# A fixed head start for the opening's work in a list scheduler, and forty refining passes

## The chip, the cores and the metric

The kernel runs as one program on the 8 cores of one Trainium2 chip. Each core has TensorE (matmuls), VectorE, ScalarE, GpSimd and SyncE, which in this kernel only issues transfers (SP's queue; GpSimd issues the others). The metric is the time on the device, in microseconds, of the slowest core. The cores do not exchange data: each takes one of 4 batches and one half of its 4096 tokens.

## The reference

One layer of a flow-matching backbone: a modulated RMS norm, one input projection that is split into q, k, v, pooling channels and gates, windowed attention beside a pooling mixer, a gated merge, an output projection, and a modulated SwiGLU. Cut to what matters:

```python
mod_x = silu(c) @ mod_w + mod_b                  # 6 shifts/scales/gates per batch
mod_c = silu(c_ctx) @ mod_w + mod_b              # the same for context tokens
hc = modulate(rms_norm(ctx, norm1_g), csh1, csc1)
kc, vc = heads(hc @ w_in[:, K and V columns])    # kc is normed per head
h = modulate(rms_norm(x, norm1_g), sh1, sc1)
proj = h @ w_in                                  # q 1024 | k 256 | v 256 | pool 512 | gates 2048
q = rope(rms_norm(q)); k = rope(rms_norm(k))     # rotary by grid row and column
attn = window_attention(q, k, v, kc, vc, sink)   # +-128 tokens and all 256 context keys
mix = (ga * (attn @ w_attn_proj) + gp * (pool(u) @ w_pool_proj)) @ w_out
x = x + g1 * mix
x = x + g2 * ((silu(a) * b) @ w_down)            # a, b = halves of modulate(rms_norm(x)) @ w_up
```

## The kernel before, in words

A core holds 2048 own tokens, 256 halo tokens and 256 context tokens, feature-major: 8 tiles of 128 features by tokens. The own tokens go in four chunks of 512 (0 to 3), the halo is chunk 4. Weights come in as float32 and are cast to bf16, by GpSimd's transfers or, for the first modulation blocks (`m1f0` to `m1f7`, 1 MB each, by SP's queue), by ScalarE or VectorE into `m1b`.

The opening does the following. Constants `fcon` (modulation bias, norm gains, c, sinks, gate bias) and rotary factors `ropf` are loaded, and x of chunk 0 into `xsta`. `n0` is its norm: squares (`sqn`, L501 on ScalarE or L502 on VectorE), eight matmuls with ones (L510), a root (L515, L517), and eight multiplications (L522). For each block `fb` of 128 features, `mod_block` casts `m1f` (L434 ScalarE, L435 VectorE) and multiplies it with silu(c) (`csil`, L481) in sixteen tiny matmuls (L545); `mod_cols` makes shift and scale columns on VectorE (L550, L553, L556); `n0.mod` modulates the chunk (L529 ScalarE, L531 VectorE) into `hall`; `kv_block` accumulates that block's part of k and v (L578, L582). Then come the context norm (`xstc`, `hcT`), the query weights `wq`, the q and k pairs (`q_pair` L755, `k_pair`, with squares L682, rotary products L688 into `pvb` and `pta`, helper matmuls L706, sums L719), the copies of v into `Vaug`, and the rotary tables (`make_rope`, L429) that the products need. The context tokens' tile lies where `m1f1` lay, so its transfer waits for that block's cast; the next x chunk needs `xsta` free, which is when all eight blocks are modulated.

After that 32 attention units (4 early ones for two kv pairs each, then two per query block) run, each with scores (L838), exponentials (L851), masks (L856), value products (L884), and between their steps "fill" work: norms and projections of the other chunks, the second half of the modulation (`m2w`, 16 blocks in a ring of three tiles, L1105), pooling, and from the ninth unit on the gates and merges (L1046). Behind them stand the output projection (L1249) and the SwiGLU (L1320, L1334).

No queue order is written out by hand. `build_program` records operations in program order with their reads, writes and a cost each. An operation with `alts` may run on either of two engines. `Trk.schedule` then plans. `forward` is a list scheduler in modelled time: at each step it takes, of what is ready, the operation with the lowest priority number, and for an operation with alternatives the engine where it comes first. Its first plan uses program order as priority. `backward` runs that plan in reverse and gives each operation the length of work behind it, its tail; the next `forward` uses minus the tail as priority. PASSES times this goes round, and the plan with the earliest modelled end is kept. That plan's order becomes each engine's instruction order, with semaphore waits where data crosses engines. The functions the change touches are here:

Of the kernel before, what the change touches and what calls it, by code (L numbers as in the profile page):

```python
# [27 lines left out]
ABIAS = 20  # L28
TABPEN = 90
TABWAIT = 10  # L30
PASSES = 12
SHARE = 1.6


# [13 lines left out]
class Trk:  # L48
# [3 lines left out]
    def __init__(self, nc):  # L52
        self.nc = nc
        self.ops = []
        self.groups = []
        self.open = {}
        self.state = {}
        self.by_tile = {}
        self.sem_handles = {}
        self.tiles = []  # L60
        self.olds = {}
        self.dead = set()
        self.order = {e: [] for e in self.ENG}
        self.finals = []
        self.prio = []
        self.bias = 0

    def tile(self, off, shape, dtype, name):
        esz = 4 if dtype == F32 else 2
# [28 lines left out]
    def op(self, eng, fn, reads=(), writes=(), dma=None, inc=True, cost=None, alts=None, nbytes=0, tab=None, sb=False):  # L98
        if alts is not None:
            eng = None  # L100
        o = Op(len(self.ops), eng, fn, dma, inc, self.COST[eng] if cost is None and eng else cost, alts, nbytes)
        if dma is not None and eng == "pool":
            o.cost = 0.9
        o.tab = tab
        o.sb = sb
        self.ops.append(o)
        deps = o.deps
        for k in reads:
            st = self._st(k, deps)
            if st["w"] is not None:  # L110
                deps.add(st["w"])
            if k[0] == "ps":
                deps.update(st["r"])
        for k in writes:
            st = self._st(k, deps)
            if st["w"] is not None:
                deps.add(st["w"])
            deps.update(st["r"])
        deps.discard(o.idx)
        for k in reads:  # L120
            self.state[k]["r"].append(o.idx)
        for k in writes:
            st = self.state[k]
            st["w"] = o.idx
            st["r"] = []
        g = self.open.pop(eng, None) if eng else None
        if g is None:
            g = len(self.groups)
            self.groups.append([])
            self.prio.append(g + self.bias)  # L130
        self.groups[g].append(o)
        o.grp = g
        if not inc:
            self.open[eng] = g
        return o
# [118 lines left out]
    def schedule(self):  # L254
        assert not self.open
        ng = len(self.groups)
        preds = [set() for _ in range(ng)]
        succ = [[] for _ in range(ng)]
# [10 lines left out]
        best = cur = self.forward(preds, succ, self.prio, TABPEN)  # L269
        for _ in range(PASSES):  # L270
            tail = self.backward(preds, succ, *cur[2:])
            cur = self.forward(preds, succ, [-x for x in tail], TABWAIT)
            if cur[0] < best[0]:
                best = cur
        glob = []
# [67 lines left out]
def build_program():  # L343
    nc = bass.Bass("TRN2", target_bir_lowering=False)
    T = Trk(nc)
# [78 lines left out]
    def dma(eng, out_ap, in_ap, key, semname, after=()):  # L424
        T.op(eng, lambda e: e.dma_start(out=out_ap, in_=in_ap), reads=list(after), writes=[key], dma=semname,  # L425
             nbytes=4 * int(np.prod(in_ap.shape)))
# [43 lines left out]
        dma("sp", m1f[i][:].rearrange("p a b c -> p (a b c)"), mod1d[fb], ("m1f%d" % i,), "m1f%d" % i)  # L470


    dma("sp", fcon[:], fcond, ("fcon",), "fcon")
    dma("sp", ropf[:], ropefd, ("ropf",), "ropf")
    load_x(0, "a")
# [10 lines left out]
    T.op("dve", lambda e: e.memset(Vaug[:, :, :, 64:66], 1.0), writes=[("Vaug", "ones")])  # L486
    T.op("dve", lambda e: e.memset(Vcaug[:, :, :, 64:66], 1.0), writes=[("Vcaug", "ones")])

    nrm = dict(sq=sqn, q="sqn", rs=rs[0], r="rs0")

    class Norm:
# [94 lines left out]
    norm_front(n0)  # L586
    for k in range(8):
        n0.hat(k)
    make_rope(0)
    for fb in range(8):  # L590
        mod_block(fb)
        mod_cols(fb)
# [5 lines left out]
    load_x(1, "b", ("wq0",))  # L598
    dma("pool", flat(wq[1][:]), wqd[1], ("wq1",), "wq1", after=[("xsth", "x")])
    make_rope(4)  # L600
    make_rope(1)


    bank = dict(fb=0, s=0, p=0, tl=0, lo=5)
# [938 lines left out]
```

How the kernel before makes its waits and increments, by code:

```python
    def replay(self, eng, e):  # L322
        for o in self.order[eng]:
            if o.fn is None:
                for s, v in o.waits:
                    e.wait_ge(self.sem(s), v)
                continue
            if o.waits and o.dma is None:
                attach, rest = o.waits[0], o.waits[1:]
            else:
                attach, rest = None, o.waits
            for s, v in rest:
                e.wait_ge(self.sem(s), v)
            ins = o.fn(e)
            if attach is not None:
                ins._wait_ge(self.sem(attach[0]), attach[1])
            if o.dma is not None:
                ins.then_inc(self.sem(o.dma), 16)
            elif o.inc:
                ins.then_inc(self.sem(eng), 1)
```

## Time and profile before

| | |
|---|---|
| median of the runs shown | 1055.45 us (lowest 1054.94) |
| the profiled execution | 1056.16 us |
| its span on the slowest core, core 0 | 1054.6 us |
| spans of the eight cores | 1046.4 to 1054.6 us |
| instructions on that core | 15129 |
| TensorE busy | 989.3 us, 94% |
| VectorE, ScalarE, GpSimd busy | 514.4, 476.7, 211.7 us |
| read from HBM | 135.14 MB |

The median is that of whole runs; the profile is one execution, with the slowest core's engines laid out in time. Times within it count from the span's start. Busy shares are averages over stages that differ: the opening is spent mostly on transfers, the middle on attention, the rest on dense matmuls. The clock shown is the share of full speed that TensorE was granted; its two levels are 1.2 and 2.4 GHz.

### The profile page before, as it was taken

Reading aid. Unit: us, or ns where it says so; the run is one execution under the profiler, and the core shown is the slowest. Engines: PE = TensorE matmul, PEld = TensorE weight load, DVE = VectorE, ACT = ScalarE, POOL = GpSimd, SP = SyncE. Lnnn points to the kernel's source line nnn. Section 1 sums busy time; section 2 is a strip of 40 time slices with the busy share of each in tenths; the row PEclk is TensorE's granted clock in tenths of the full one; section 3 lists DMA queues with packets and bytes.
Section 4 is the critical chain, followed back from the end, with each engine's and each line's share of the span. In section 5 each row is a group of like instructions: output and inputs, shape, how many; then the busy total and the mean of one; then the engine's idle time right before and its main releaser. Section 6 shows DMA issues by size and latency. Waiting matters only on the chain.

```text
span 1054.6 us, 15129 instructions; the slowest of 8 cores (1046.4 to 1054.6 us)
## 1 busy us (share of the span) xinstructions
PE 989.3 (94%) x6206; PEld 465.1 (44%) x6206; DVE 514.4 (49%) x925; ACT 476.7 (45%) x639; POOL 211.7 (20%) x239
## 2 busy tenths in 40 slices
PE   1577897999999999999999999999999999999998
PEld 0334453544444444455444444444444444444443
DVE  3489977776656656553247642124322135321244
ACT  2478876687988788663228841110011100111100
POOL 0231433655334547211210000000000000000000
PEclk9689988999999999999999999999999999999999
DMA  9986746733444547903760034220042220022034
GB/s 233 297 244 149 121 74 108 124 57 58 75 63 60 89 62 110 171 1 69 260 170 1 1 72 78 40 41 0 10 83 39 40 40 1 3 38 41 1 145 174
DMA packets 24502, 90.80 MB, mean 86 GB/s; under 512 B 2672, under 2 KB 3568, under 8 KB 20976
## 3 DMA queue, kind: packets, MB, share of 16 engines
q0 software_dynamic: 16416, 53.71, 30.9%
q1 hardware_dynamic: 8016, 36.11, 9.7%
q8 instruction: 49, 0.80, 0.3%
q14 instruction: 21, 0.17, 0.1%
HBM read 135.14 MB, written 8.39 MB: 136 GB/s over the span
## 4 chain that ended last, share of the span: by engine, by line
PE 86%; DMA 6%; DVE 5%; ACT 2%; issue 1%; POOL 0%; SPq 0%; DVEq 0%; POOLq 0%
PE psall L1320 29%; PE psall L1046 18%; PE psall L1334 14%; PE psall L1249 5%; PE psall L650 5%; PE psall L838 4%; PE psall L884 4%; PE psall L941 3%; DMA m1f<-mod 2%; DMA xstc<-ctxT 2%; DVE pT L856 1%; DMA m2w<-mod 1%; PE psall L779 1%; PE psall L898 1%; ACT pT L851 1%
## 5 line engine op out<-in xcount | busy, mean ns | idle before, releaser
L1320 PE MATMUL psall<-h2T,wu 128*128 128x512 bf16 x1408 | 304.7, 379 | 0.0
L1320 PEld LDWEIGHTS psall<-h2T,wu 128*128 128x128 bf16 x1408 | 137.8, 98 | 166.1
L1323 ACT ACTIVATE sil<-psall 128x512 f32<-128x512 f32 x88 | 52.5, 597 | 338.6 <-PE psall L1320 338.5
L1324 DVE TENSOR_TENSOR actT<-psall,sil 128x512 bf16<-128x512 f32 x88 | 60.9, 692 | 234.3 <-PE psall L1320 228.4
L851 ACT ACTIVATE pT<-psall 128x1024 bf16<-128x1024 f32 x160 | 158.0, 1023 | 18.8 <-PE psall L838 17.8
L1334 PE MATMUL psall<-actT,wd 128*128 128x512 bf16 x704 | 152.4, 379 | 0.0
L1337 DVE SCALAR_TENSOR_TENSOR xacc<-psall,dotc,xacc 128x512 f32<-128x512 f32 x96 | 72.1, 751 | 80.1 <-PE psall L1334 80.1
L1334 PEld LDWEIGHTS psall<-actT,wd 128*128 128x128 bf16 x704 | 68.9, 98 | 83.0
L1046 PE MATMUL psall<-hall,rg 128*128 128x512 bf16 x320 | 75.6, 379 | 0.6 <-ACT csc L1068 0.6
L425 POOL DMA_DIRECT2D wu<-w_up_p x22 | 11.8, 534 | 282.6 <-PE psall L1320 280.4
L856 DVE TENSOR_TENSOR pT<-pT,cmt 128x1024 bf16<-128x1024 bf16 x64 | 59.6, 932 | 15.8 <-ACT pT L851 15.6
L650 PE MATMUL psall<-hall,wq 128*128 128x512 bf16 x224 | 54.7, 388 | 0.5 <-ACT sroot L634 0.4
L425 POOL DMA_DIRECT2D rg<-w_c x60 | 33.7, 562 | 90.3 <-PE psall L1046 28.8
L884 PEld LDWEIGHTS psall<-Vaug,pT 128*128 128x128 bf16 x768 | 41.3, 98 | 23.6 <-issue 8.4
L884 PE MATMUL psall<-Vaug,pT 128*128 128x65 bf16 x768 | 46.0, 194 | 4.1 <-DVE Otok L891 4.1
L429 POOL TENSOR_TENSOR hall<-csc,csc 128x512 bf16<-128x512 f32 x24 | 30.5, 1272 | 87.7 <-DVE rdt L888 47.5
L1046 PE MATMUL psall<-hall,cw 128*128 128x512 bf16 x192 | 45.4, 379 | 0.0
L1046 PEld LDWEIGHTS psall<-hall,rg 128*128 128x128 bf16 x320 | 30.0, 98 | 34.5 <-issue 2.0
L884 PE MATMUL psall<-Vcaug,pT 128*128 128x65 bf16 x512 | 43.6, 193 | 0.0
L1249 PE MATMUL psall<-hall,wo 128*128 128x512 bf16 x192 | 43.4, 379 | 0.0
L1083 DVE SCALAR_TENSOR_TENSOR csc<-csc,psall 128x512 f32<-128x512 f32 x32 | 22.0, 687 | 41.8 <-PE psall L1046 41.2
L429 POOL TENSOR_TENSOR qT<-ta,sroot 128x512 bf16<-128x512 f32 x27 | 36.2, 1340 | 19.9 <-DVE ta L639 11.8
(186 smaller groups left out, 1274.7 us busy)
## 6 DMA issues: line engine op xcount, KB each, us to landing
rg<-w_c POOLq DMA_DIRECT2D x60, 256.0 KB, 4.0
wu<-w_up_p POOLq DMA_DIRECT2D x22, 512.0 KB, 5.0
m1f<-mod SPq DMA_DIRECT2D x8, 1024.0 KB, 30.0
m2w<-mod POOLq DMA_DIRECT2D x16, 512.0 KB, 7.0
xacc<-xT SPq DMA_DIRECT2D x4, 2048.0 KB, 8.6
out<-xacc SPq DMA_DIRECT2D x32, 256.0 KB, 2.1
cw<-w_c POOLq DMA_DIRECT2D x6, 768.0 KB, 19.8
xsta<-xT SPq DMA_DIRECT2D x2, 2048.0 KB, 12.1
```

The lines of the kernel that those rows point to most:

```text
L429: f = lambda e: e.tensor_tensor(out=out, in0=in0, in1=in1, op=op)
L650: T.op("pe", lambda e, j=j: e.matmul(ps[pb][:, :n], lhsT=wt[:, j, c0:c0 + 128], rhs=src(j), start=(j == 0), stop=(j == 7)), reads=[wtk, sk ...
L851: T.op("act", lambda e: e.activation(out=pT[pslot][:].rearrange("p a b -> p (a b)"), in_=psall[:, sp * 1024:(sp + 1) * 1024], func=AF.Exp, ...
L856: T.op("dve", lambda e: e.tensor_tensor(out=pv8, in0=pv8, in1=masks[:, mi:mi + 1, :].to_broadcast([128, 8, 128]), op=ALU.mult), reads=[pk, ...
L884: T.op("pe", lambda e, rhs=rhs, sl=sl, ki=ki, r=r: e.matmul(ps[ob][:, r * 65:(r + 1) * 65], lhsT=pT[sl][:, hf, r * 128:(r + 1) * 128], rhs ...
L1046: T.op("pe", lambda e, k=k: e.matmul(ps[b], lhsT=lf(k), rhs=rf(k), start=(k == 0), stop=(k == nk - 1)), reads=wkk + kf(k), writes=[PS(b)], ...
L1249: T.op("pe", lambda e, k=k, mt=mt: e.matmul(ps[b], lhsT=wo[:, k, j * 128:(j + 1) * 128], rhs=mt, start=(k == 0), stop=(k == 7)), reads=[(" ...
L1320: T.op("pe", lambda e, k=k, ab=ab: e.matmul(ps[bs + ab], lhsT=wu[us][:, ab, k, :], rhs=h2T[:, k, cc * 512:(cc + 1) * 512], start=(k == 0), ...
L1323: T.op("act", lambda e: e.activation(out=sil[si][:], in_=ps[bs], func=AF.Silu), reads=[PS(bs)], writes=[slk], tab="si")
L1324: T.op("dve", lambda e: e.tensor_tensor(out=actT[:, fi, cc * 512:(cc + 1) * 512], in0=ps[bs + 1], in1=sil[si][:], op=ALU.mult), reads=[PS( ...
L1334: T.op("pe", lambda e, fi=fi: e.matmul(ps[b], lhsT=wd[ws][:, fi, j * 128:(j + 1) * 128], rhs=actT[:, fi, cc * 512:(cc + 1) * 512], start=( ...
L1337: T.op("dve", lambda e: e.scalar_tensor_tensor(out=xacc[cc][:, j, :], in0=ps[b], scalar=dotc[:, 3, j:j + 1], in1=xacc[cc][:, j, :], op0=AL ...
```

## The change

A set `first` collects the groups (an operation, or a run of matmuls planned as one) recorded while `lead` is true. In each of the later passes these groups get the priority g - 1e6, which puts them ahead of all others in program order among themselves; the very first plan is as before. `lead` is true for the two small loads, the load of x chunk 0, the eight modulation blocks' loads, the head-and-mask constants `cmt`, the key/value weights, silu, the sinks' exponentials, the small constants, and the tables of `make_rope(0)`. `make_rope(0)` and `make_rope(1)` are recorded here now, and no longer further down. PASSES goes from 12 to 40. No operation is added, removed or resized; alternatives may go to other engines.

```diff
-PASSES = 12
+PASSES = 40
...
+        self.first = set()
+        self.lead = False
...
             self.prio.append(g + self.bias)
+            if self.lead:
+                self.first.add(g)
...
             tail = self.backward(preds, succ, *cur[2:])
-            cur = self.forward(preds, succ, [-x for x in tail], TABWAIT)
+            cur = self.forward(preds, succ, [g - 1e6 if g in self.first else -x for g, x in enumerate(tail)], TABWAIT)
...
+    T.lead = True
     dma("sp", fcon[:], fcond, ("fcon",), "fcon")
     dma("sp", ropf[:], ropefd, ("ropf",), "ropf")
     load_x(0, "a")
...
     T.op("dve", lambda e: e.memset(Vcaug[:, :, :, 64:66], 1.0), writes=[("Vcaug", "ones")])
+    make_rope(0)
+    T.lead = False
+    make_rope(1)
...
     for k in range(8):
         n0.hat(k)
-    make_rope(0)
     for fb in range(8):
...
     make_rope(4)
-    make_rope(1)
```

The new lines shift those below them by 4 to 8: L502 of before is L510, L435 is L439, L556 is L564.

SP's queue in the opening, before: the loads of x (`xsta`), of the blocks `m1f0` to `m1f7`, of constants and rotary factors, and of the context tokens.

```order
L425 DMA xsta_47_85<-xT 128x4096
L425 DMA m1f0_13_55<-mod1 128x2048
L425 DMA m1f1_14_56<-mod1 128x2048
L425 DMA m1f2_15_57<-mod1 128x2048
L425 DMA fcon_3_45<-fcon 128x186
L425 DMA m1f3_16_58<-mod1 128x2048
L425 DMA m1f4_17_59<-mod1 128x2048
L425 DMA m1f6_19_61<-mod1 128x2048
L425 DMA m1f5_18_60<-mod1 128x2048
L425 DMA m1f7_20_62<-mod1 128x2048
L425 DMA ropf_25_67<-rope_f 128x200
L425 DMA xstc_49_87<-ctxT 128x2048
```

And now:

```order
L429 DMA fcon_3_45<-fcon 128x186
L429 DMA ropf_25_67<-rope_f 128x200
L429 DMA xsta_47_85<-xT 128x4096
L429 DMA m1f0_13_55<-mod1 128x2048
L429 DMA m1f1_14_56<-mod1 128x2048
L429 DMA m1f2_15_57<-mod1 128x2048
L429 DMA m1f3_16_58<-mod1 128x2048
L429 DMA m1f4_17_59<-mod1 128x2048
L429 DMA m1f5_18_60<-mod1 128x2048
L429 DMA m1f6_19_61<-mod1 128x2048
L429 DMA m1f7_20_62<-mod1 128x2048
L429 DMA xstc_49_87<-ctxT 128x2048
```

The two small loads moved to the front, and blocks 5 and 6 changed places. On GpSimd the order was key/value weights, `cmt`, the query weights `wq0` (which wait for block 6's columns), then seven table operations; now it is `cmt`, key/value weights, seven table operations, `wq0`. An eighth table operation is VectorE's, in both.

VectorE around the last modulation block and the context norm, before:

```order
L435 CAST m1b1_22_64<-m1f7_20_62 128x2048
L553 SCALAR_TENSOR_TENSOR modab_8_50<-psall,fcon_3_45 128x2
L556 TENSOR_SCALAR modab_8_50<-modab_8_50,fcon_3_45 128x2
L550 TENSOR_TENSOR modab_8_50<-psall,fcon_3_45 128x2
L429 TENSOR_TENSOR rope4_53_91<-ropf_25_67 128x128
L553 SCALAR_TENSOR_TENSOR modab_8_50<-psall,fcon_3_45 128x2
L502 TENSOR_TENSOR sqn_23_65<-xstc_49_87 128x2x256 x2
L556 TENSOR_SCALAR modab_8_50<-modab_8_50,fcon_3_45 128x2
L915 COPY hal_26_68<-hall_27_69 128x8x8
L435 CAST Vaug_35_73<-psall 128x8x64
L522 TENSOR_TENSOR xstc_49_87<-xstc_49_87,rs0_24_66 128x256 x3
L688 SCALAR_TENSOR_TENSOR pvb0_40_78<-psall,fcon_3_45,rope0_52_90 128x1024
```

And now:

```order
L558 TENSOR_TENSOR modab_8_50<-psall,fcon_3_45 128x2
L561 SCALAR_TENSOR_TENSOR modab_8_50<-psall,fcon_3_45 128x2
L510 TENSOR_TENSOR sqn_23_65<-xstc_49_87 128x2x256
L564 TENSOR_SCALAR modab_8_50<-modab_8_50,fcon_3_45 128x2
L539 TENSOR_SCALAR hall_27_69<-xsta_47_85,modab_8_50 128x512
L921 COPY hal_26_68<-hall_27_69 128x8x8
L439 CAST Vaug_35_73<-psall 128x8x64 x2
L530 TENSOR_TENSOR xstc_49_87<-xstc_49_87,rs0_24_66 128x256
L694 SCALAR_TENSOR_TENSOR pvb0_40_78<-psall,fcon_3_45,rope0_52_90 128x1024
```

VectorE has none of the casts of `m1f` any more (it had four of the eight; ScalarE now has all) and modulates all eight blocks of chunk 0 (`hall` from `xsta`; it did two). Of the four context squares it has one, not two. Two copies of v stand here, not one.

TensorE at the same place, before:

```order
L510 MATMUL psall<-sqn_23_65,ones_2_44 128x256 x8
L578 MATMUL psall<-hall_27_69,wkv_51_89 128x512 x2
L582 MATMUL psall<-wkv_51_89,hall_27_69 128x256 x4
L706 MATMUL psall<-psq0_39_77,cmt_1_43 128x512 x2
L755 MATMUL psall<-hall_27_69,wq0_37_75 128x512 x16
L706 MATMUL psall<-pvb0_40_78,cmt_1_43 128x512 x2
```

And now:

```order
L518 MATMUL psall<-sqn_23_65,ones_2_44 128x256 x8
L586 MATMUL psall<-hall_27_69,wkv_51_89 128x512 x2
L590 MATMUL psall<-wkv_51_89,hall_27_69 128x256 x4
L712 MATMUL psall<-psq0_39_77,cmt_1_43 128x512 x2
L712 MATMUL psall<-pvb0_40_78,cmt_1_43 128x512 x2
L761 MATMUL psall<-hall_27_69,wq0_37_75 128x512 x24
```

The matmul on the rotary product `pvb0` stands ahead of the query projections now. Counted over the whole program (before, then now): ScalarE's casts of v 7 and 4, of pooling weights 4 and 2; VectorE's 2 and 5, 4 and 6. VectorE's modulations of the halo 2 and 4, of chunks 2 and 3 together 6 and 3. From within the third block of gate matmuls (L1046) to the end TensorE's rows are the same in both.

## Rows read from the trace of the kernel before

**Rows 1.** The page: busy time by engine, and the granted clock in 40 slices.
```profile
PE 989.3 (94%) x6206; PEld 465.1 (44%) x6206; DVE 514.4 (49%) x925; ACT 476.7 (45%) x639; POOL 211.7 (20%) x239
...
PEclk9689988999999999999999999999999999999999
```

**Rows 2.** Windows of core 0: stretch, length, busy by engine, clock, transfer share, GB/s.
```profile
0.00:60.00 60.00, 24.70 (x210) 13.09 (x211) 26.26 (x57) 26.19 (x31) 8.84 (x14) 0.80 0.92 258
50.00:55.00 5.00, 4.46 (x23) 2.29 (x21) 3.25 (x4) 2.65 (x5) 3.13 (x3) 0.72 0.53 100
100.00:200.00 100.00, 88.23 (x886) 46.97 (x884) 78.20 (x161) 72.96 (x111) 42.07 (x46) 0.91 0.64 107
165.00:170.00 5.00, 1.59 (x22) 0.73 (x20) 2.72 (x8) 2.62 (x4) 1.79 (x2) 0.88 1.06 161
170.00:175.00 5.00, 5.00 (x20) 1.60 (x19) 2.19 (x5) 2.67 (x4) 2.03 (x2) 0.50 1.01 170
200.00:1055.00 855.00, 846.66 (x4936) 389.43 (x4935) 373.44 (x654) 344.14 (x449) 149.57 (x170) 1.00 0.33 65
```

**Rows 3.** The chain that ended last, in order of time: start, length, what.
```profile
26.84 23.23 DMA xstc<-ctxT
```

**Rows 4.** VectorE's timeline: start, length, instruction, count, idle before it and releaser.
```profile
45.93 1.23 DVE L435 CAST m1b<-m1f 128x2048 bf16<-128x2048 f32 x1 [0.96 <-DMA m1f<-mod]
...
50.09 2.14 DVE L502 TENSOR_TENSOR sqn<-xstc 128x512 bf16<-128x512 f32 x2 [0.80 <-DMA xstc<-ctxT]
...
55.13 0.69 DVE L435 CAST Vaug<-psall 128x512 bf16<-128x512 f32 x1 [0.92 <-PE psall L582]
...
80.91 3.49 DVE L502 TENSOR_TENSOR sqm<-xsta 128x1024 bf16<-128x1024 f32 x3
```

**Rows 5.** The cores: span and mean granted clock.
```profile
core 0: 1054.6 us, clock 0.976
core 1: 1046.4 us, clock 0.989
```

**Rows 6.** A window of core 1, columns as in rows 2.
```profile
165.00:170.00 5.00, 4.90 (x56) 2.59 (x56) 4.42 (x9) 4.29 (x7) 1.79 (x2) 1.00 1.02 151
```

**Rows 7.** ScalarE's timeline.
```profile
29.66 0.22 ACT L481 ACTIVATE csil<-fcon 128x16 bf16<-128x16 f32 x1 [4.50 <-DMA fcon<-fcon]
...
42.24 1.89 ACT L434 ACTIVATE m1b<-m1f 128x2048 bf16<-128x2048 f32 x1
```

**Rows 8.** The context tokens' tile: shortest, median, longest (ns), first and last start.
```profile
L501 ACT ACTIVATE sqn<-xstc x2: 614/622/630, 50.1 to 50.6; 128x512 bf16<-128x512 f32 x2
L502 DVE TENSOR_TENSOR sqn<-xstc x2: 693/1112/1532, 50.1 to 50.7; 128x512 bf16<-128x512 f32 x2
```

**Rows 9.** TensorE's timeline.
```profile
52.29 1.27 PE L510 MATMUL psall<-sqn,ones 128*128 128x256 bf16 x8
...
54.06 0.60 PE L578 MATMUL psall<-hall,wkv 128*128 128x512 bf16 x2 [0.50 <-ACT hall L529]
...
56.73 3.62 PE L755 MATMUL psall<-hall,wq 128*128 128x512 bf16 x16
...
134.41 3.62 PE L650 MATMUL psall<-hall,wkv 128*128 128x512 bf16 x8
```

**Rows 10.** GpSimd's timeline.
```profile
43.83 0.53 POOL L425 DMA_DIRECT2D wq<-w_q  x1 [41.07 <-DVE modab L556]
46.23 6.90 POOL L429 TENSOR_TENSOR rope<-ropf 128x512 f32<-128x512 f32 x7 [1.87 <-DMA ropf<-rope_f]
```

**Rows 11.** The constants' tile: the column step that ends each block.
```profile
L556 DVE TENSOR_SCALAR modab<-modab,fcon x8: 219/225/1002, 32.2 to 52.2; 128x2 f32<-128x2 f32 x8
```

**Rows 12.** Lines kept apart by form, 0 to 200 us: busy us, mean ns, idle before.
```profile
L531 DVE TENSOR_SCALAR hall<-xsta,modab 128x512 bf16<-128x512 f32 x5 | 2.8, 555 | 0.0
...
L851 ACT ACTIVATE pT<-psall 128x1024 bf16<-128x1024 f32 x37 | 37.6, 1027 | 0.5 <-PE psall L884 0.5
```

**Rows 13.** Transfers issued from 0 to 45 us: count, KB, us to landing.
```profile
wq<-w_q POOLq DMA_DIRECT2D x1, 1024.0 KB, 11.1
```

## The prediction

> **What bounds the kernel now.** I read the page first, then the cores, then TensorE's busy time stretch by stretch, and last the engines' own timelines in the opening. The page says that TensorE is busy for 94% of the span, and that its granted clock is below full only in the first seven or so of 40 slices [rows 1]. The stretches show where the rest is lost: from 200 us to the end TensorE is busy 846.7 of 855 us at full clock, from 100 to 200 us it is busy 88.2 of 100 at 0.91, and ahead of 60 us only 24.7 of 60 [rows 2]. So nothing behind 200 us can give more than 8.3 us, and whatever this change moves has to move the moment at which the long full stretch begins. From within TensorE's third block of gate matmuls on, the two orders hold the same rows on TensorE to the end, so from there on the kernels differ only by a shift.
>
> Before 50 us the wire is the bound. The context tokens are asked for at 26.84 us and land 23.23 us later, at 50.07, behind all modulation blocks in the same queue [rows 3]; the last modulation block lands just before its cast at 45.93 [rows 4]. Both wait for the same bytes in both kernels. From 55 to about 200 us VectorE and ScalarE are the bound, with the wire second: between 100 and 200 us VectorE is busy 78.2 and ScalarE 73.0 of 100 us [rows 2].
>
> One more thing is to be seen before any sum: core 0 ends 8.2 us behind core 1 with the same program [rows 5]. Between 165 and 170 us core 0's TensorE was busy 1.59 us of 5 and then ran 5 us at a granted clock of 0.50, its 1.2 GHz level; core 1's was busy 4.90 of 5 at 1.00 [rows 2, 6]. A stall in the middle costs twice, once as idle time and once at half clock.
>
> **The change, part by part.**
>
> *Constants, rotary factors, silu and exp.* The constants are now the first transfer, not the fifth, so silu no longer waits until 29.66 us [rows 7], and the modulation matmuls can follow each block from the first on. What that is worth is read from what comes last: each block still waits for its own transfer, and a cast and its matmuls fit between two blocks. Worth 0. It costs 0 too: x now lies behind 193 KB of small rows, and were even 5 us lost there, x's norm would end near 30 us and the blocks still to come would cover it. If that cover is gone, x's norm is late next.
>
> *All eight modulation casts on ScalarE.* Its cast takes 1.89 us, VectorE's 1.23; the seventh and eighth cast began 3.7 us apart, at 42.24 and 45.93 [rows 4, 7]. The last block is cast by 47.9 us, and all but the last step of its columns is done before the context tokens land at 50.07. Worth 0; if blocks came closer than 1.9 us, the casts would be late next.
>
> *The last block and the context norm.* Here the path runs. Before, VectorE squared two context slices (0.69 and 1.53 us [rows 8]) and then did the last scale column; ScalarE modulated, and TensorE's last key/value block began at 54.06 [rows 9]; VectorE's copy of it begins at 55.13 [rows 4]. Beside the squares GpSimd was building rotary tables, until 53.1 us [rows 10], and the column step took up to 1.00 us where its median is 0.225 [rows 11]. In the changed order the tables are long made: VectorE squares one slice (0.69), does the column (0.22) and modulates itself (0.56 [rows 12]), ready at 51.6. But ScalarE now squares three slices, 3 x 0.62 = 1.87 us [rows 8], so the norm's eight matmuls, which stand ahead of the last block on TensorE, start at 51.95 and take 1.27 us [rows 9], to 53.2. With 1.05 us for the block, VectorE's copy can begin at 54.25, not 55.13. **Gain 0.9 us.** Bounds: 0 (the tokens land later) and 2.6 (the whole 54.06 - 51.6 and its wait goes).
>
> *One copy of V moves from ScalarE to VectorE right there*, 0.69 us [rows 4]. The rotary product stands behind it, and TensorE's matmul on that product now stands ahead of the query projection that it stood behind. Of the 0.9 I give back 0.5 (bounds 0 and 0.69; nearer the upper, since VectorE had no gap there).
>
> *The SP and GpSimd queues.* Block 6 is now seventh, not sixth, and the query weights wait for its columns. They were issued at 43.83 [rows 10]; the seventh block was cast from 42.24 to 44.13 [rows 7], and with sixteen tiny matmuls and three VectorE steps behind it (an estimate of 1.2 us) the issue comes at 45.3, 1.5 us later. They took 11.1 us to land [rows 13], at 54.9; their first matmul ran at 56.73 [rows 9]. Now that matmul can run only from about 57, behind the rotary product, and the weights land at 56.4: costed at 0 with 0.6 us of cover, bound +0.9 (second rival). The seven table operations leave 46 to 53 us on GpSimd; nothing waited for them but the context squares, counted above. The next loads of x are issued when the last block is modulated, 2.4 us sooner, while the transfer engines are half idle (0.53 of 50 to 55 us [rows 2]); VectorE, not the wire, takes them up, so 0, bounded by the 2.4.
>
> *What the later passes made of 55 to 200 us.* Counted over the whole program, VectorE has five more casts out of PSUM (three of V, two of pooling weights), two more narrow modulations and three fewer wide ones. With 0.69 for a cast [rows 4], 0.56 for a wide modulation [rows 12] and some 0.4 (an estimate) for a narrow one, 3.45 + 0.8 - 1.7, that is +2.5 us on VectorE and nearly as much less on ScalarE, where VectorE is idle for 22 of 100 us. I cost it at 0: those 22 us hide it; bounds +2.5 and -2.5 (it is relief for ScalarE, busy 73 of 100). Three exponentials of 1.03 us [rows 12] now stand ahead of ScalarE's modulations of the second chunk, and one square where three, 3.49 us, stood ahead of VectorE's norm [rows 4]; TensorE gets scores and value products to do meanwhile. 0, within 3 us either way.
>
> **Sum.** The profiled execution took 1056.16 us (span 1054.6). 1056.16 - 0.9 + 0.5 = 1055.8. It lies 0.7 above the median of the runs shown, 1055.45, so for the median: **1055.0 us**.
>
> *A rule beside the row.* Of two equal squares the one took 0.69 us and the other, with GpSimd's tables under way, 1.53 [rows 8, 10]. The Trainium skill, page "SBUF — State Buffer", section "SBUF: two separate sides", says more than that a shared port slows both: whichever of the two engines starts first holds it for its whole instruction and the other is fully blocked. [...]
>
> **The rivals.**
>
> 1. *Two queues share the wire in turn.* From 43.83 to 50 us the query weights (GpSimd's queue) and the last block and context tokens (SP's) are in flight together; once the latter are in, the rate falls to 100 GB/s over 50 to 55 us [rows 2]. If both queues get equal turns, weights issued 1.5 us later leave half of 1.5 us to the other queue: the tokens land 0.75 us sooner, and so does all behind them: 1055.0 - 0.75 = 1054.3. The Trainium skill, page "DMA: Bandwidth & Descriptors", section "Queues, rings and completion order", describes such a turn, packet by packet. For it: the two were in flight together for 6 us. Against: one landing, with nothing to compare it to.
>
> 2. *The late query weights become the wait.* Place: TensorE's first query projection. It decides when they land behind 57.0 us. At worst the x load, 2.4 us sooner, takes half of the wire from them for 2.4 us: 56.4 + 1.2 = 57.6, 0.9 behind the 56.73 of before, and the gain is gone: 1055.45 + 0.9 = 1056.3.
>
> 3. *VectorE's added work and one more half-clock stretch (slower than before).* Place: 100 to 200 us. If the 2.5 us lie on VectorE's path, TensorE waits for them, and one group at half clock costs 1.8 us (eight matmuls took 3.62 us at 134.41, sixteen the same 3.62 at 56.73 [rows 9]). 1055.0 + 2.5 + 1.8 = 1059.3. It decides from the point where VectorE's gaps in that stretch are used up. For it: VectorE is the busier of the two. Against: TensorE waits for ScalarE too, which is relieved.
>
> 4. *The middle stalls shrink.* If the new order does on the slowest core what chance did on core 1, the time is 8.2 us less, 1046.8; half of it, 1050.9. For it: the stall at 165 us came on one core and not on the other, so a little in order or timing decides it. Against: the modulation weights of the second half, which TensorE reads there, stand in much the same places of its order.
>
> 5. *The change does next to nothing*: the wire fixes the opening, and later passes only permute. 1055.45, inside my own case.
>
> **How the numbers follow.** My case with the fifth rival 0.38 (1053.5 to 1056.5), the first 0.10, the second 0.14, the third 0.18, the fourth 0.20. Predicted is the likeliest, 1055.0. The range takes in the third with its spread, up to 1060.0, and the fourth down to 1048.5; about 0.08 is left out at either side. Two per cent, about what a measurement of this kernel can tell from no change, is 21 us. For faster by that, a third of the 65 us in which TensorE is idle [rows 1] would have to go, and 35 of them lie ahead of 60 us [rows 2], where the wire rules: 0.01. For slower by that, four mechanisms like the third: 0.02. Within: 0.97.
>
> **What would show it.** In the changed profile: silu at a few us; the context tokens landing at 50 us, give or take 1; the last key/value block ended near 54.25; GpSimd empty between its tables and the query weights at about 45.3; the first query projection near 57. TensorE's busy time and clock between 100 and 200 us tell the middle. I am wrong in the opening if the tokens land more than 1 us away, and wrong in the middle if TensorE's lost time between 60 and 200 us changes by more than 3 us on the core that sets the time.

## The result, and the profile after

The changed kernel took **1060.28 us** (median of 7 runs), the kernel before 1055.45 on the same chip: ratio **1.0042**, 95% interval 1.0028 to 1.0057. The ratio leaves out two of the seven runs of each kernel, which took 1118 to 1193 us (in the changed kernel's two, one die's cores had a lower granted clock), so it is not the quotient of the medians. Run again (the eighth experiment) the changed kernel gave 1.0037, 1.0024 to 1.0050. That is well inside 2%, but it is a loss of some 4 to 5 us, and I had forecast a gain of 0.5. 1060.28 also lies just above my range.

The cores first. Of the changed kernel, span and granted clock:

```profile
core 0: 1058.7 us, clock 0.974
core 1: 1045.9 us, clock 0.984
core 2: 1049.0 us, clock 0.982
core 3: 1056.1 us, clock 0.973
core 4: 1057.6 us, clock 0.985
core 5: 1050.7 us, clock 0.981
core 6: 1047.1 us, clock 0.993
core 7: 1055.4 us, clock 0.973
```

They fall into two groups, four at 1045.9 to 1050.7 and four at 1055.4 to 1058.7. Core 1 is where it was [rows 5]; core 0 is 4.1 us later. So the question is what cores 0, 3, 4 and 7 have in common. In the trace it is their first query projection: it begins at 59.6 to 60.4 us on these four and at 54.7 to 57.1 on the others. What stays equal comes first: windows of core 0 (columns as in rows 2).

```profile
100.00:200.00 100.00, 89.48 (x891) 48.14 (x890) 81.44 (x167) 76.44 (x115) 37.64 (x41) 0.93 0.61 106
200.00:1055.00 855.00, 849.61 (x4964) 391.19 (x4962) 373.67 (x657) 344.29 (x452) 155.55 (x177) 1.00 0.33 66
```

Against [rows 2] TensorE is busier in both stretches, not idler: it does 28 more matmuls between 200 and 1055 us (4964 against 4936), so it was behind by then. At 100 us it was behind by 34 (0 to 60 us: 196 against 210, 60 to 100 us: 161 against 181): against core 0 of the kernel before, the time was lost before 100 us. The opening itself went as hoped, on VectorE of core 0:

```profile
52.64 1.29 DVE L439 CAST Vaug<-psall 128x512 bf16<-128x512 f32 x2 [2.24 <-PE psall L590]
```

The V copies begin at 52.64, 2.5 us before the 55.13 of [rows 4]. And yet the first query projection is later. TensorE of core 0, and then of core 1 (start, length, instruction, count, idle before it and releaser):

```profile
55.52 0.60 PE L712 MATMUL psall<-pvb,cmt 128*128 128x512 bf16 x2 [1.12 <-DVE pvb L694]
60.37 1.89 PE L761 MATMUL psall<-hall,wq 128*128 128x512 bf16 x4 [4.25 <-DMA wq<-w_q]
```

```profile
54.27 0.61 PE L712 MATMUL psall<-pvb,cmt 128*128 128x512 bf16 x2 [1.11 <-DVE pvb L694]
54.72 5.34 PE L761 MATMUL psall<-hall,wq 128*128 128x512 bf16 x24
```

Core 0 is ready at 56.1 and waits 4.25 us for the query weights (wq0); in the kernel before it began at 56.73 [rows 9]. Core 1 doesn't wait. After its wait core 0's TensorE runs at the 0.50 level, 1.2 GHz, and again from 80 to 90 us:

```profile
60.00:65.00 5.00, 4.63 (x11) 1.65 (x12) 0.13 (x1) 0.00 (x0) 2.33 (x1) 0.50 0.94 279
...
80.00:90.00 10.00, 7.21 (x24) 1.98 (x23) 8.76 (x17) 8.84 (x13) 1.70 (x2) 0.50 0.95 199
```

In the kernel before both stretches ran at 1.00, with 24 and 34 matmuls for the 11 and 24 here.

The chain of waits on core 0, up to that projection (start, length, what), says where the weights lost their time (behind it ScalarE's row for the cast at its head, block 6's):

```profile
43.45 1.92 ACT m1b L438
...
45.51 1.20 POOL rope L433 x4
46.71 0.49 issue
47.20 13.12 DMA wq<-w_q
```

```profile
43.45 1.91 ACT L438 ACTIVATE m1b<-m1f 128x2048 bf16<-128x2048 f32 x1 [2.67 <-DMA m1f<-mod]
```

Two things: wq0 is issued at 47.20 (before: 43.83 [rows 10]), and takes 13.12 us to land (before: 11.1 [rows 13]). GpSimd's timeline shows what stood ahead of the issue:

```profile
45.51 1.47 POOL L433 TENSOR_TENSOR rope<-ropf 128x128 f32<-128x128 f32 x4 [37.35 <-ACT m1b L438]
47.20 0.59 POOL L429 DMA_DIRECT2D wq<-w_q  x1 [0.23 <-issue]
```

The last four of the seven rotary tables write a tile that lies over block 6's weights, so they wait for that block's cast (GpSimd had been idle for 37.35 us), and the issue stands behind them. SyncE's queue of core 0 shows what joined wq0 on the wire:

```profile
50.27 0.33 SPq L429 DMA_DIRECT2D xsta<-xT  x1
60.40 0.33 SPq L429 DMA_DIRECT2D xsth<-xT  x1
60.77 0.44 SPq L429 DMA_DIRECT2D xstb<-xT  x1
87.39 0.33 SPq L429 DMA_DIRECT2D xstd<-xT  x1
```

xsta is the third chunk of x, 2 MB, first squared near 90. It goes out when the last block of chunk 0 is modulated, and as that gained time, so did this load: 50.27 in place of 54.12. The transfers of core 0 by queue, from 50 to 54 us and then from 54 to 60 (software is GpSimd's queue, here wq0 alone; hardware is SyncE's, here xsta alone; packets, MB, share of 16 engines):

```profile
q0 software_dynamic: 84, 0.69, 105.1%
```

```profile
q1 hardware_dynamic: 64, 1.05, 59.8%
q0 software_dynamic: 49, 0.28, 36.5%
```

Alone, wq0 moves 0.69 MB in 4 us. Once xsta's packets come (1.05 MB in 64 packets, 16 KB each) wq0's last 0.28 MB take 6 us. On core 1, with wq0 issued at 45.64, it landed after 8.6 us, nearly done when xsta's packets came. By the packets of the eight cores, 0.15 to 0.25 MB of wq0 were still to be moved on cores 0, 3, 4 and 7 when xsta's first packet came, and at most 0.05 MB on the others. In the kernel before wq0 took 10.5 to 11.8 us on all eight cores and had landed 2.2 us after xsta's issue (mean); when xsta's first packet came there, 0.9 to 2.4 us behind its issue, wq0 had at most 0.07 MB left, and on four cores nothing: the two barely met.

### The profile page after: what moved, and what is told of

The parts are those of the page before. It is cut to its first block, busy times and chain, and to the rows that moved or that the text cites. A ratio compares the mean times of both kernels' runs of the same rounds, so it can differ in the third digit from the quotient of the medians.

```text
span 1058.7 us, 15122 instructions; the slowest of 8 cores (1045.9 to 1058.7 us)
## 1 busy us (share of the span) xinstructions
PE 994.4 (94%) x6206; PEld 465.9 (44%) x6206; DVE 509.4 (48%) x930; ACT 477.8 (45%) x633; POOL 211.6 (20%) x239
## 4 chain that ended last, share of the span: by engine, by line
PE 86%; DMA 6%; DVE 4%; ACT 2%; issue 1%; SPq 0%; POOL 0%; DVEq 0%; POOLq 0%; ACTq 0%
PE psall L1326 29%; PE psall L1052 18%; PE psall L1340 14%; PE psall L1255 5%; PE psall L656 5%; PE psall L844 4%; DMA m1f<-mod 3%; PE psall L890 3%; PE psall L947 3%; DMA m2w<-mod 2%; PE psall L785 1%; DMA wq<-w_q 1%; DVE pT L862 1%; PE psall L761 1%; ACT pT L857 1%; PE psall L518 1%
## 5 line engine op out<-in xcount | busy, mean ns | idle before, releaser
L656 PE MATMUL psall<-hall,wq 128*128 128x512 bf16 x224 | 54.5, 388 | 1.3 <-ACT sroot L640 1.1
L890 PE MATMUL psall<-Vcaug,pT 128*128 128x65 bf16 x512 | 43.2, 193 | 0.0
L433 POOL TENSOR_TENSOR qT<-ta,sroot 128x512 bf16<-128x512 f32 x28 | 37.8, 1352 | 23.4 <-DVE ta L645 12.4
```

What stands on the lines that cost most here:

```text
L433: f = lambda e: e.tensor_tensor(out=out, in0=in0, in1=in1, op=op)
L656: T.op("pe", lambda e, j=j: e.matmul(ps[pb][:, :n], lhsT=wt[:, j, c0:c0 + 128], rhs=src(j), start=(j == 0), stop=(j == 7)), reads=[wtk, sk ...
L890: T.op("pe", lambda e, rhs=rhs, sl=sl, ki=ki, r=r: e.matmul(ps[ob][:, r * 65:(r + 1) * 65], lhsT=pT[sl][:, hf, r * 128:(r + 1) * 128], rhs ...
```

## The experiments

Four theories. **A**: the loss is the late wq0. **B**: it is the order in the middle (60 to 200 us). **C**, a sharper A: two loads meet, xsta against wq0's end. **D**: xsta is better late whatever else happens. In all the edits but the fourth the computed plan is kept and only named groups are moved in it (in the third, sixth, seventh, tenth and eleventh wq0 also waits for another operation), so that all other rows stay. The kernel before was run beside each: runs 1 to 4 on one chip (1057.1 us), 5 to 8 and 9 to 12 in two sessions on another (1055.9 and 1057.8 us), so the ratios are what to compare.

Measured: us, the mean over the eight cores of each trace (landing is taken from SyncE's issue of xsth, which waits for wq0):

```
kernel                     ratio (95%)              wq0 issued, took    V copy   query proj.  span
before                     1                        43.7   11.0         54.1     55.7         1051.2
after                      1.0042 (1.0028-1.0057)   46.6   11.1         52.8     58.0         1052.6
1 rope4 behind wq0         1.0029 (1.0012-1.0045)   46.9   11.6         53.6     58.8         1052.8
2 xsta behind              0.9981 (0.9964-0.9999)   46.9    9.6         53.1     57.1         1051.1
3 wq0 a block earlier      1.0023 (1.0002-1.0044)   43.0   11.9         56.1     59.6         1054.3
4 forty passes, no head    0.9992 (0.9969-1.0014)   43.7   11.4         54.6     57.7         1051.7
5 before, xsta behind      1.0009 (0.9987-1.0031)   43.8   11.2         54.5     56.2         1051.0
6 before, wq0 late         1.0136 (1.0117-1.0156)   52.7   14.9         54.4     67.7         1064.2
7 wq0 at block 6's landing 1.0019 (1.0007-1.0031)   43.2   11.7         54.5     58.0         1052.5
8 after again              1.0037 (1.0024-1.0050)   46.9   11.9         53.4     59.0         1053.6
9 last block moved ahead   0.9983 (0.9957-1.0010)   47.8    9.8         52.6     57.6         1053.1
10 7 and 9 together        0.9999 (0.9979-1.0019)   44.4   11.7         53.0     56.2         1051.7
11 6 with xsta behind      1.0078 (1.0064-1.0092)   53.0    9.2         54.5     62.2         1059.8
12 1 and 2 together        0.9998 (0.9989-1.0007)   47.7    9.2         53.8     57.6         1051.8
```

**1. The four rope4 instructions behind wq0.**

```
+        order = self.shift(order, ["rope4"], ["wq0"])
```

(`order` is the computed plan, `best[1]`; `shift` puts the groups of the first list directly behind the last group of the second.)

> The changed kernel with one move: GpSimd's four instructions for the second halo table (rope4), which stood ahead of the issue of the first query weights (wq0), stand right behind it. All other engines keep every row. Theory A (the loss is the late query weights): wq0 is then issued on core 0 at about 46 us in place of 47.2, the query projections start some 1.2 us earlier than 60.4, and the time falls by about 1 us, to 1059 (ratio to the kernel before 1.003). Theory B (the loss lies in the order of the middle, 60 to 200 us): no difference from the changed kernel, 1.0042 of the kernel before.

1.0029, and wq0 issued no sooner (46.95 on core 0): with the tables gone it waits for the columns of block 6 itself. The four tables stood in front of the issue, but waited for the same block, and cost nothing that the trace shows. Of A's two halves this one is small.

**2. The third chunk's x behind xsth and xstb.**

```
+        order = self.shift(order, ["x2"], ["xstb"])      # x2: the issue of xsta's second load
```

> The changed kernel with one move on SyncE's queue: the load of the third chunk of x (2 MB into xsta, needed only near 100 us) stands behind the loads xsth and xstb, so that wq0 has the wire for itself; all else is kept. Theory A with the shared wire as its larger half: wq0 is still issued at 47.2 on core 0 but lands some 2.5 to 3 us sooner, the query projections start at about 57.5, and the late cores (0, 3, 4, 7) end 3 us earlier: 1057 (ratio 1.0015); cores 1, 2, 5, 6, where the two loads did not meet, are unchanged. Theory A with the late issue alone: nothing changes (1.0042). Theory B: nothing changes. Against it: the third chunk's load comes some 8 us later and could be late in its turn, then the first squares of that chunk would wait for a DMA.

0.9981: one row moved on SyncE's queue takes off the whole loss. Against the changed kernel's 1.0042 that is 6 thousandths (against the first run's 1.0029, on the same chip, 5), and the middle is word for word the changed kernel's, so B falls. SyncE's queue of core 0:

```profile
54.92 0.33 SPq L439 DMA_DIRECT2D xsth<-xT  x1
55.30 0.43 SPq L439 DMA_DIRECT2D xstb<-xT  x1
55.83 0.38 SPq L439 DMA_DIRECT2D xsta<-xT  x1
82.71 0.33 SPq L439 DMA_DIRECT2D xstd<-xT  x1
```

xsth, which waits for wq0, goes out at 54.92 in place of 60.40, with wq0 issued at 46.69: 8.2 us in place of 13.1. xstb and xstd behind it go out 5 us sooner, too. In this trace the cores lie between 1049.5 and 1053.1 us. Over all runs that the ratio counts the slowest core is at 1053.8 us in the mean and the fastest at 1047.9, where the changed kernel has 1058.2 and 1047.8: the move takes 4.4 us from the slowest core and nothing from the fastest. A spread of some 6 us stays, and the kernel before has one of 7.6.

Even without xsta beside it wq0 did not always take 8.2 us: on three cores 8.2 to 8.9, on five 9.9 to 10.8, and on four of those five the projection still waits for it, 0.6 to 1.8 us. What slows it there no run shows. On core 4 its packets filled the transfer engines from 50 to 53 us as on core 0 (100.8% of their time on both), but moved 0.42 MB where core 0's moved 0.63. My expectation that cores 1, 2, 5 and 6 would be left unchanged was wrong by name: which cores are late changes from run to run (0, 3, 4, 7 in the first trace; 0, 2, 5, 6, 7 in the eighth run's).

The move has a second effect, since xsth and xstb now go ahead of 2 MB. That this is not what helps is seen in the fifth run, where the same move gives nothing, and in the eighth, where no core waits for either load.

**3. wq0 one block earlier** (with moves 1 and 2).

```
+        self.groups[self.marks["wq0"][0]][0].deps = {self.groups[self.marks["modab5"][0]][0].idx}
```

> The changed kernel with wq0 issued one block earlier (it waits for the columns of block 5 in place of block 6), the four rope4 instructions behind it and the third chunk's x behind xstb; TensorE, VectorE and ScalarE keep every row. Theory A: wq0 is issued at about 43 us, as in the kernel before or sooner, lands by 54 to 55, and the query projections start when the V copies let them, at about 54.5 on every core, 2 us before the kernel before: the time is 1052 to 1054 (ratio 0.998). Theory B (middle): still 1059 to 1060. Risk: wq0's packets beside the last blocks' weights delay those, each us of it then comes off the gain.

1.0023, not the gain that I expected. wq0 landed at 55.0, but the projections began at 59.6. The risk that I named was the wrong one: the last blocks' weights came in time (cast at 45.37 on core 0), it was the context tokens behind them that wq0 pushed back, to 51.7 on core 0 and 53.3 on core 4. The chain of core 0:

```profile
28.11 23.62 DMA xstc<-ctxT
51.73 0.02 issue
51.76 0.64 ACT sqn L521
52.40 0.05 issue
52.44 1.98 PE psall L530 x8
54.42 0.85 PE psall L598 x2
55.27 0.52 PE psall L602 x4
```

TensorE's norm sums (L530) stand ahead of chunk 0's last key/value matmuls (L598, L602), so late context tokens make late V copies.

**4. Forty passes without the head start.**

```
-PASSES = 12
+PASSES = 40
```

> The kernel before with 40 backward passes and no head start (the changed kernel's order of instructions is the same word for word with 12 passes as with 40, so the passes alone do nothing there; without the head start they choose another order from about 90 us on and leave the opening as it was). Theory A: the opening and wq0 are those of the kernel before, so what it differs by is the middle's order alone: within 3 us of 1055.5, either sign (ratio 0.998 to 1.003). Theory B (forty passes' order in the middle costs): slower, about 1.004.

0.9992: the passes cost nothing. One part of the expectation was wrong: this order leaves the kernel before's from about 50 us on, not from 90. TensorE's first query projection now stands behind the second product of the key pair, as in the changed kernel, and so begins at 57.7 in place of 55.7; the time doesn't show it. So 2 us of a late first projection can be made good, if only its order and not its weights are late. In the changed kernel the number of passes played no part at all: with 12 in place of 40 it is the same program.

**5 and 6. The kernel before, with one half of the trouble each.**

```
5: +        order = self.shift(order, ["x2"], ["xstb"])
6: +        order = self.shift(order, ["wq0"], ["modab7"])
   +        self.groups[self.marks["wq0"][0]][0].deps = {self.groups[self.marks["modab7"][0]][0].idx}
```

> The kernel before with the move of the second run alone: the third chunk's x (xsta) behind xsth and xstb on SyncE's queue, all else kept. Theory C (the loss is two loads meeting: the third chunk's x enters the wire while wq0 is still landing): in the kernel before on core 0 wq0 was issued at 43.83 and had landed by 54.95, and xsta was issued only at 54.12, so they hardly meet there and the move gives nothing: ratio 0.999 to 1.001. Theory D (the third chunk's load is better late whatever else happens): about 0.996, as much as the second run gained on the changed kernel.

> The kernel before with wq0 alone late: it is issued behind the columns of block 7 in place of block 6, at about 48 us in place of 43.8 on core 0, and stands behind GpSimd's table work; everything on TensorE, VectorE, ScalarE and SyncE's queue keeps its row. Theory C: wq0 then lands at about 60, having shared the wire with the third chunk's x from 54 us on; the query projections start at about 60.5 in place of 56.7, and the time is 3 to 4.5 us over the kernel before: ratio 1.003 to 1.0043. Theory B (the loss of the changed kernel lies in its middle): wq0's place costs nothing, 1.000.

The fifth: 1.0009 (0.9987 to 1.0031), no difference, and D's 0.996 lies outside. Where wq0 and xsta don't meet, moving xsta gives nothing: D falls. The sixth: the sign of A and C, and three times the size: 1.0136. I had the issue at 48, but all seven tables were now ahead of it and it came at 53.83 on core 0, a microsecond behind xsta:

```profile
47.02 4.94 POOL rope L440 x6
51.96 0.89 issue
52.85 0.98 POOL rope L440
53.83 15.12 DMA wq<-w_q
```

With 2 MB of xsta beside it from its first packet on, wq0 takes 15.12 us.

**7. wq0 when block 6's weights have landed** (with moves 1 and 2).

```
+        self.groups[self.marks["wq0"][0]][0].deps = {self.groups[self.marks["land6"][0]][0].idx}
```

> The changed kernel with the second run's move (xsta behind xsth and xstb), the four rope4 instructions behind wq0, and wq0 issued as soon as block 6's weights have landed rather than when their columns are made; TensorE, VectorE and ScalarE keep every row. wq0 is issued at about 43.8 us in place of 46.7 to 47.2, its first packets use the wire between 46 and 49 that the second run left half empty, and it lands by 53. Theory C: the query projections start when the V copies let them, 55 to 57.5, at most 1.5 us before the second run's: ratio 0.997 (0.9965 to 0.999). Against it: in the third run, with wq0 issued at 43 behind block 5, the context rows landed at 53.3 on core 4 in place of 48 to 50, the V copies came late, and the projections started at 61.5: if the context rows still land behind wq0 here, the ratio is 1.001 or more.

1.0019: the case against it came. wq0 went out at 43.2 and landed at 55.0, and the context tokens landed later: at 50.2 in the mean of the cores in place of the second run's 48.8, with the V copies at 54.5 in place of 53.1.

**8. The changed kernel again.**

> The changed kernel itself again, on this chip, so that the others stand beside it: all theories 1.0042 of the kernel before (1.0028 to 1.0057). On the cores whose query projections start at 59.5 or later the span should again be the longest.

1.0037, and this run holds the cleanest comparison, since both groups ran side by side. Cores 0, 2, 5, 6, 7: wq0 took 12.4 to 14.7 us, projections from 59.4 to 61.6, spans 1055.4 to 1058.3. Cores 1, 3, 4: 8.8 to 10.3 us, 56.3 to 57.4, spans 1045.5 to 1049.3. A projection 3.5 us late is an end 9 us late. Where it grows is seen by setting core 5 beside core 3. Two windows (60 to 70, 80 to 90 us), of core 5 and then of core 3:

```profile
60.00:70.00 10.00, 9.86 (x34) 3.96 (x35) 3.02 (x5) 3.74 (x6) 2.83 (x1) 0.72 1.00 326
80.00:90.00 10.00, 6.84 (x22) 1.84 (x22) 8.99 (x17) 8.70 (x13) 1.85 (x2) 0.50 1.03 174
```

```profile
60.00:70.00 10.00, 10.00 (x63) 6.01 (x61) 7.31 (x9) 7.43 (x12) 5.36 (x2) 0.99 0.98 316
80.00:90.00 10.00, 8.69 (x65) 4.30 (x63) 9.14 (x20) 9.33 (x15) 0.00 (x0) 0.80 0.88 202
```

TensorE of core 5 had been idle for 3.5 us and does 34 matmuls in 60 to 70 us, at a mean clock of 0.72; core 3 does 63 at 0.99. Between 80 and 90 us core 5 is at the 0.50 level throughout, and core 3 is back at 0.99 from 84 us. Two later groups of the same matmuls, of core 5 and then of core 3:

```profile
116.25 3.63 PE L656 MATMUL psall<-hall,wq 128*128 128x512 bf16 x16 [0.39 <-ACT sroot L640]
...
190.52 3.63 PE L656 MATMUL psall<-hall,wkv 128*128 128x512 bf16 x16
```

```profile
109.90 3.63 PE L656 MATMUL psall<-hall,wq 128*128 128x512 bf16 x16 [0.39 <-ACT sroot L640]
...
181.59 3.63 PE L656 MATMUL psall<-hall,wkv 128*128 128x512 bf16 x16
```

So core 5 is 3.4 us behind core 3 at the projections (60.14 against 56.72), 6.4 at 110 us and 8.9 at 180, and no more later. The first growth falls ahead of 100 us, in and around the two stretches above. The second falls between 150 and 180 us, where the five late cores ran at 0.89 to 0.94 from 155 to 185 us and the three others at 1.00; from 92 to 200 us the late ones' TensorE waits 2.1 to 4.2 us for the modulation weights (`m2w`), the others' 0.7 to 1.0. The loads behind wq0 in SyncE's queue (xsth, xstb) go out 5.2 us later on core 5 (60.16 against 55.00), but they are not the reason: between 60 and 92 us no engine of any core waits for them (core 5's first square of xsth starts at 73.1 us, of xstb at 80.2). That these stretches are the growth is read from the trace; no run changed the clock by itself. Nor is the tie strict: core 0 of the first run began its projections at 60.99 us and ended at 1052.9.

On one chip, with the twelfth run below as the mended kernel, the eighth gives 1.0037 (1.0024 to 1.0050) against 0.9998 (0.9989 to 1.0007).

**9 and 10. Chunk 0's last block ahead of the context's norm** (9 with moves 1 and 2; 10 also with the seventh's).

```
+        order = self.shift(order, ["modab7", "kv7"], ["scale7"])
+        order = self.shift(order, ["cnorm"], ["psq0"])
+        order = self.shift(order, ["chat0"], ["pvb0"])
```

> The changed kernel with the third chunk's x behind xsth and xstb (the second run's move), the rope4 instructions behind wq0, and the last of chunk 0 taken out from behind the context rows: block 7's third column instruction, its scale and shift and its six key and value matmuls stand ahead of the context's squares and norm sums, the first square of the key pair ahead of the context's root, and the first product of the key pair ahead of the context's first multiplication. In the second run the V copies began at 53.1 on core 0, behind the norm sums, and the query projections at 57.0, 2 us after wq0 had landed (54.9). Expected: V copies at about 51, query projections at about 55.0 to 55.5, held by wq0; mean span 2 us under the second run's, ratio 0.996 (0.994 to 0.998). Against it: the context's norm comes 1 us later, and if that is what the next waits end on, the ratio stays at 0.998.

> The same, with wq0 issued as soon as block 6's weights have landed, as in the seventh run. There the context rows landed at 50.8 in place of 48.4, and took the last block and the V copies with them to 55.2; with the last block ahead of them that chain is cut. Expected: wq0 issued at 43.3, landed at 54.5, V copies at about 51.2, query projections at 55; the ratio is that of the ninth run within 0.001. If it is as slow as the seventh run (1.002), it was not the last block's place behind the context rows that made that run slow.

The ninth: 0.9983 with 1 inside its interval. The V copies came at 52.6, a good microsecond before the twelfth run's 53.8 and not 2; the projections not at all sooner (57.6 in both), since they start when wq0 lands. The tenth: V copies at 53.0 (seventh: 54.5), projections at 56.2 (58.0), ratio 0.9999 (1.0019). So by the two starts it was the last block's place behind the context tokens that had eaten the seventh run's earlier weights; the ratio doesn't show it, since its intervals, 0.9979 to 1.0019 and 1.0007 to 1.0031, overlap.

**11. The sixth run with xsta behind.**

```
 (the sixth's edit)
+        order = self.shift(order, ["x2"], ["xstb"])
```

> The sixth run (the kernel before with wq0 behind GpSimd's tables and block 7's columns, issued at 52 to 54 us) with the third chunk's x behind xsth and xstb, so that wq0 has the wire for itself. In the sixth run it took 15.1 us to land, with 2 MB of x issued a microsecond ahead of it. Theory C: alone it takes some 9 us, the query projections start at about 62.5 in place of 67.7 (mean over the cores), and the time falls from 1.0136 to 1.006 to 1.009 of the kernel before. If the meeting costs nothing it stays at 1.013.

1.0078, as expected, with the projections at 62.2 (expected 62.5). The same move that gave nothing in the fifth run gives 0.6% here. wq0's issue is as late as in the sixth (53.0), but alone it lands in 9.2 us in place of 14.9:

```profile
wq<-w_q POOLq DMA_DIRECT2D x1, 1024.0 KB, 15.1
```

```profile
wq<-w_q POOLq DMA_DIRECT2D x1, 1024.0 KB, 9.4
```

(DMA issues of core 0, the sixth run first: KB and us to landing.) The meeting is 5.7 us of the delay, the late issue the rest, and the late issue alone still costs 0.8% here. This pair, on the kernel before's own order, settles C: the two intervals (1.0117 to 1.0156, 1.0064 to 1.0092) lie apart.

**12. Moves 1 and 2 together**, the control of 9 and 10.

> The second run's kernel with the rope4 instructions behind wq0, as a control on the same chip for the ninth and tenth run: wq0 issued at 46.5 to 47, landed by 55, query projections at 57, ratio 0.998 of the kernel before (0.9965 to 1.000).

0.9998. With the second run's 0.9981 (0.9964 to 0.9999) it says that the changed kernel, mended, equals the kernel before or is a few tenths of a per cent faster at most. No version here beats the kernel before beyond doubt.

## Why the prediction was wrong

**The last block and the context norm: right in mechanism, too small.** Copy forecast at 54.25, measured at 52.64 on core 0. The context tokens landed at about 48.4, 1.7 us before the 50.07 of [rows 3], more than the 1 us that I had named as a sign of being wrong there. That is my first rival, which I had at 0.75 us: wq0 had hardly begun beside them (0.08 MB moved by 50 us), and where it is issued sooner, in the third and the seventh run, they land at 51.7 and 50.2 in the mean. It is bought with a later wq0.

**The V copy moved, and the product ahead of the projections: right.** I had the first projection possible "only from about 57". It is at 57.1 (mean, second run), against 55.7 in the kernel before; on the four cores there that don't wait for wq0 it is at 55.6 to 57.5. The gain at the V copies ends there, and that is why the mended kernel only draws level. That I let this delay pass as cover was lenient, but it isn't the loss: the fourth run has it too.

**The SP and GpSimd queues: here it failed.** The step was the query weights landing at 56.4, with their late issue and xsta's earlier one both costed at 0 under "0.6 us of cover". "In the changed order the tables are long made": three were, four were not, and which ones could be read before, from the table's tile lying over block 6's weights. "The issue comes at 45.3": it came at 47.20 on core 0, 46.6 in the mean; of that the tables are little (first run: 46.95), and most is block 6 itself: I let its cast begin at the 42.24 of the kernel before's seventh block, and it waited for its own landing until 43.45. "11.1 to land": 13.1. I took a landing time from a run in which wq0 shared the wire with the tokens at its start, and carried it over to one in which it shared its end with xsta. Without xsta it was 8.2 on core 0 (second run). So it landed not at 56.4 but at 60.3, and the first projection began 3.6 us behind the kernel before's instead of at about 57.

**The second rival was the mechanism, at a fifth of its price.** "0.9 behind the 56.73": it was 3.6 behind. I let xsta take half of the wire for 2.4 us; it was issued 3.9 us sooner and moved 1.05 MB to wq0's 0.28 between 54 and 60 us. And I stopped at the projection. Behind it TensorE runs at 0.50 from 60 to 65 and from 80 to 90 us and waits longer for the modulation weights later on, so that 3.4 us became 8.9 (eighth run). The slowest of eight cores sets the time, and in each of the three traces in which the loads meet some cores are late, not always the same.

**Middle: costing it at 0 was right**, as far as the runs tell (second run: the changed kernel's middle, 0.9981; twelfth: 0.9998; both also hold the earlier V copies). The sign that I had named would have said otherwise: from 60 to 200 us core 0's TensorE was idle for 18.6 us, 3.5 less than the 22.1 before. It was a poor sign, since matmuls at half clock count as busy twice as long. The third rival, priced at 1059.3, is the nearest in time for the wrong reason: the half clock came, but behind the late weights, at 60 to 65 and 80 to 90 us, and not through VectorE's added work at 100 to 200.

## What to carry to other kernels

When a change frees a buffer sooner, look at which load that starts, and at which load that is due sooner is still in flight on another queue: here they shared the wire, and the early one cost more than the change gave. Take a landing time over to a new schedule only with its neighbours on the wire. Follow a late load past the first instruction that waits for it: set a late core beside one that is in time, and see where the distance grows. Put a transfer that isn't needed for 30 us behind the one that is needed next.

## What was unexpected in the hardware

- Two queues in flight did not share evenly: with xsta's packets beside it (1.05 MB in 64, 16 KB each), wq0 (8 KB packets) got 0.28 of 1.33 MB between 54 and 60 us. The Trainium skill, page "DMA: Bandwidth & Descriptors", section "Queues, rings and completion order", has queues take turns packet by packet. Counted in the trace's packets the turns were not equal (64 of xsta's to wq0's 34, the other 15 of its 49 being under 512 bytes); whether these packets are the page's turns, no run shows.
- The second load did not start at once. xsta's first packet came 0.9 to 2.4 us behind its issue in the kernel before, where wq0 was nearly or quite in, and 2.8 to 4.3 us behind it in the changed kernel, in the middle of wq0.
- The same 1 MB load took 8.2 to 10.8 us without xsta (second run), 11.0 with its start shared (before, mean), 12.6 to 13.2 with its end shared (changed kernel, four cores) and 14.9 with 2 MB issued a microsecond ahead of it (sixth, mean).
- One program on eight cores split in two groups 9 us apart (eighth run), by when wq0 was in. One row moved on another queue (second run) took 4.4 us from the slowest core and nothing from the fastest.
